# One stage of a two-block network: the decays' exponentials joined, and a product moved from GpSimd to VectorE

**Profiler page.** How to read it: one execution, slowest core, us unless ns; L and a number is a source line. 1 busy time by engine, 2 the same in 40 slices (tenths; PEclk the granted TensorE clock), 3 DMA queues, 4 the chain that set the end, 5 groups by cost and what they waited for, 6 DMA issues and landing times.

```text
span 2832.5 us, 43562 instructions
## 1 busy us (share of the span) xinstructions
PE 2704.3 (95%) x17753; PEld 1962.7 (69%) x17753; DVE 1689.9 (60%) x2221; ACT 657.0 (23%) x1141; POOL 206.1 (7%) x219
## 2 busy tenths in 40 slices
PE   5899798999999999999989999999989999999998
PEld 4455455888878878888745555565667788788887
DVE  7678776555447665554465656654365575655554
ACT  4133443111010021110133333332341211211102
POOL 2000141000000010000031111110000000100001
PEclk8999899999999999999999999999999999999999
DMA  7476402333333333333211121111123333233332
GB/s 248 121 234 211 130 23 67 97 96 90 100 92 89 90 88 89 97 94 95 80 40 34 36 56 41 34 56 57 43 56 84 96 105 117 69 93 94 96 96 74
DMA packets 393994, 255.53 MB, mean 90 GB/s; under 512 B 19879, under 2 KB 376832, under 8 KB 393728
## 3 DMA queue, kind: packets, MB, share of 16 engines
q1 hardware_dynamic: 390256, 243.63, 29.2%
q0 software_dynamic: 2320, 5.11, 0.6%
q10 hardware_dynamic: 1280, 4.78, 0.4%
HBM read 250.60 MB, written 2.10 MB: 89 GB/s over the span
## 4 chain that ended last, share of the span: by engine, by line
PE 83%; DVE 3%; issue 1%; ACT 1%; POOL 0%; DVEq 0%; ACTq 0%; POOLq 0%
PE PS L833 15%; PE PS L832 15%; PE PS L834 15%; PE PS L1588 5%; PE PS L848 3%; PE PS L849 3%; PE PS L847 3%; PE PS L1563 3%; PE PS L1677 1%; PE PS L1569 1%; PE PS L1793 1%; PE PS L1373 1%; PE PS L1454 1%; PE PS L1815 1%; PE PS L1703 1%
## 5 line engine op out<-in xcount | busy, mean ns | idle before, releaser
L858 DVE CAST WH<-W 128x1024 fp32r<-128x1024 f32 x304 | 213.3, 702 | 418.4 <-PE PS L834 372.4
L833 PE MATMUL PS<-XNL,WH 128*128 128x512 f32 x960 | 381.7, 398 | 0.0
L860 DVE TENSOR_TENSOR WL<-W,WH 128x1024 fp32r<-128x1024 f32 x304 | 374.5, 1232 | 10.4
L832 PE MATMUL PS<-HH,WH 128*128 128x512 f32 x672 | 262.1, 390 | 0.2 <-DVE HL L2886 0.2
L834 PE MATMUL PS<-HH,WL 128*128 128x512 f32 x672 | 261.5, 389 | 0.0
L833 PE MATMUL PS<-HL,WH 128*128 128x512 f32 x672 | 261.5, 389 | 0.0
L833 PEld LDWEIGHTS PS<-XNL,WH 128*128 128x128 f32 x960 | 180.8, 188 | 41.6 <-issue 0.5
L834 PE MATMUL PS<-XNH,WL 128*128 128x512 f32 x512 | 202.1, 395 | 0.0
L832 PE MATMUL PS<-XNH,WH 128*128 128x512 f32 x512 | 200.0, 391 | 0.0
L832 PE MATMUL PS<-XN2H,WH 128*128 128x512 f32 x448 | 178.0, 397 | 11.4 <-issue 7.5
L834 PE MATMUL PS<-XN2H,WL 128*128 128x512 f32 x448 | 177.4, 396 | 0.0
(11 more groups left out here) (507 smaller groups left out, 4676.5 us busy)
## 6 DMA issues: line engine op xcount, KB each, us to landing
ARENA<-in_ada_w SPq DMA_DIRECT2D x80, 512.0 KB, 5.1
W<-in_ffn_w SPq DMA_DIRECT2D x64, 512.0 KB, 4.0
W<-in_w_in SPq DMA_DIRECT2D x51, 512.0 KB, 4.1
W<-in_ffn_w_gate SPq DMA_DIRECT2D x44, 512.0 KB, 3.8
W<-in_ffn_w_up SPq DMA_DIRECT2D x44, 512.0 KB, 3.8
W<-in_ffn_w_down SPq DMA_DIRECT2D x32, 512.0 KB, 4.1
W<-in_sc_w_in SPq DMA_DIRECT2D x24, 512.0 KB, 3.8
W<-in_ada_w SPq DMA_DIRECT2D x16, 512.0 KB, 4.9
```

The lines of the kernel that those rows point to most:

```text
L832: nc.tensor.matmul(dst, WH[:, h, c], hi(k), start=(start and k == 0), stop=False)
L833: nc.tensor.matmul(dst, WH[:, h, c], lo(k), start=False, stop=False)
L858: nc.vector.tensor_copy(WH[:, h, :], W[:, s, 0:D]).then_inc(parted, 1)
L860: nc.vector.tensor_tensor(WL[:, h, :], W[:, s, 0:D], WH[:, h, :], ALU.subtract).then_inc(freed[s], 1)
```

**Timings so far.**

| what | value |
|---|---|
| time, median of 3 runs | 2838.55 us (2834.31 to 2838.98) |
| profiled execution | 2834.31 us, its span 2832.5 us |
| busy over the span | TensorE 95%, VectorE 60%, ScalarE 23%, GpSimd 7% |
| the scan's four passes | from about 344 to 430 us of the span |
| 363 to 383 us, 20.00 us long | TensorE busy 20.00, VectorE 15.82, ScalarE 7.44, GpSimd 9.99; granted clock 1.00 |
| starts of the second `inside` block in the chain, by pass | 359.36, 379.95, 400.53 and 422.83 us |

**Reference program.**

```python
def segsum_exp(a):
    l = a.shape[-1]
    mask = jnp.tril(jnp.ones((l, l), dtype=bool))
    return jnp.exp(jnp.where(mask, a[..., :, None] - a[..., None, :], -jnp.inf))

def ssd_scan(xs, dt, a, bm, cm, h0):
    ...
    a_cs = jnp.cumsum(dtc * a.astype(f32).reshape(g, e), axis=2).transpose(0, 3, 4, 1, 2)
    xdt = x * dtc[..., None]
    cb = jnp.einsum('bclgn,bcsgn->bcgls', cc, bc)
    y_diag = jnp.einsum('bcgls,bgecls,bcsgep->bclgep', cb, segsum_exp(a_cs), xdt)
    decay_to_end = jnp.exp(a_cs[..., -1:] - a_cs)
    states = jnp.einsum('bclgn,bgecl,bclgep->bcgepn', bc, decay_to_end, xdt)
    chunk_decay = jnp.exp(a_cs[..., -1]).transpose(3, 0, 1, 2)

    def step(h, inp):
        dcy, st = inp
        return h * dcy[..., None, None] + st, h
    ...
    y_off = jnp.einsum('bclgn,bgecl,cbgepn->bclgep', cc, jnp.exp(a_cs), h_in)
    y = (y_diag + y_off).reshape(b, t, nh, p)
    return y.astype(xs.dtype), h_final.reshape(b, nh, p, n)
```

**Patch.** Four things change inside the scan. The product CE moves from GpSimd to VectorE, between the products MSSD and the differences. The difference is now formed on VectorE in full: four `tensor_scalar` operations of 128x128, each subtracting one chunk's own sum and taking the minimum with zero, take the place of one 128x512 `tensor_tensor` minimum. The exponential on ScalarE needs no bias any more, so one activation of 128x512 takes the place of four of 128x128. The negated sums (one 128x96 operation ahead of the passes) are dropped, and GpSimd's passes become a hardware loop.

```diff
--- before.py
+++ after.py
@@ -494,18 +494,18 @@
         zs_act = prog("zs_act", "silu")
         cv_dve = prog("cv_dve", " ".join(f"a{j} b{j} c{j}" for j in range(XBC_TILES)))
         cv_act = prog("cv_act", " ".join(f"s{j}" for j in range(XBC_TILES)))
-        dt_dve = prog("dt_dve", "skip neg abs u d r ru corr pos sp dt dta acs less tot wdt")
+        dt_dve = prog("dt_dve", "skip neg abs u d r ru corr pos sp dt dta acs tot wdt")
         dt_act = prog("dt_act", "aexp e l dte dcy")
         ss_pe = prog("ss_pe", " ".join(f"tx{c}" for c in range(NA)) + " tb0 tb1 cb0 cb1 acs tot")
         ss_act = prog("ss_act", "tx0 tx2 tx4 tb0 tb1")
         ss_dve = prog("ss_dve", "tx1 tx3 tx5 cb0 cb1")
-        sl_pool = prog("sl_pool", "b d0 d1 d2 d3 ce0 ce1 ce2 ce3", loop=True)
+        sl_pool = prog("sl_pool", "b d0 d1 d2 d3", loop=True)
         sl_pe = prog("sl_pe", "st f2 f3 h0 y", loop=True)
         rp_pe, rp_dve = prog("rp_pe", "f0 f1", loop=True), prog("rp_dve", "df0 df1", loop=True)
         sl_act = prog("sl_act", "ea0 l0 ea1 l1 ea2 l2 ea3 l3", loop=True)
         xw_dve = prog("xw_dve", " ".join(f"x{d}{i}" for i in range(NPAIR) for d in range(2)))
-        sl_dve = prog("sl_dve", "xdt0 xdt1 m0 df2 m1 df3 "
-                      "f_c0 b_c1 f_0 b_3 f_1 b_2 f_2 b_1 f_3 b_0 m2 m3 h0 h1 y gy", loop=True)
+        sl_dve = prog("sl_dve", "xdt0 xdt1 m0 ce0 df2 m1 ce1 df3 "
+                      "f_c0 b_c1 f_0 b_3 f_1 b_2 f_2 b_1 f_3 b_0 m2 ce2 ce3 m3 h0 h1 y gy", loop=True)
         ada2_dve = prog("ada2_dve", "g1 g2 g3")
         gn_act = prog("gn_act", "sq0 sq1 root0 sq2 sq3 root1")
         ho_pe = prog("ho_pe", "o0 o2 o4 o6")
@@ -1076,7 +1076,7 @@
 
             pool.wait_ge(dt_dve.sem, dt_dve.done("dta"))
             pool.wait_ge(ss_act.sem, ss_act.done("tb1"))
-            for i in range(NPAIR):
+            with pool.Fori(0, NPAIR) as i:
                 pool.wait_ge(sl_pe.sem, sl_pe.before("st", i))
                 nc.gpsimd.tensor_copy(BPAIR, BTOK[:, :, ds((i // 2) * HEAD, HEAD)]).then_inc(sl_pool.sem, sl_pool.step("b"))
                 for q in range(4):
@@ -1088,12 +1088,6 @@
                     nc.gpsimd.tensor_tensor(
                         DIAG[:, q % 2, :, :], mid(const["tri_b" if d else "tri_f"], NT),
                         DT["dta"][:, d, 0:NT, ds(i * 2 + e, 1)].broadcast_to([P, NT, P]), ALU.mult).then_inc(sl_pool.sem, sl_pool.step(f"d{q}"))
-                pool.wait_ge(sl_pe.sem, sl_pe.before("y", i))
-                for q in range(4):
-                    pool.wait_ge(sl_act.sem, sl_act.done(f"ea{q}", i))
-                    nc.gpsimd.tensor_tensor(
-                        CE[0:HEAD, q, :], BC0[0:HEAD, 1, ds(i // 2, 1), 0:T].rearrange("p a t -> p (a t)"), EACS[0:HEAD, q % 2, :],
-                        ALU.mult).then_inc(sl_pool.sem, sl_pool.step(f"ce{q}"))
             for st in (norm_ffn[0], norm_sc, norm_ffn[1], norm_mix2):
                 scaled_pool(pool, st, SQ_MIX2)
             for k in range(1, KD - 1):
@@ -1416,7 +1410,6 @@
 
                     d, e = divmod(q, 2)
                     h = slice(e * HEAD, (e + 1) * HEAD)
-                    pe.wait_ge(sl_pool.sem, sl_pool.done(f"ce{q}", i))
                     for c in range(NT):
                         t = slice(c * P, (c + 1) * P)
                         mm = nc.tensor.matmul(bank[5][h, t], HT[0:HEAD, d, c, h], CE[0:HEAD, q, t], start=False, stop=(d == 1 and c == NT - 1))
@@ -2206,14 +2199,11 @@
                     act.wait_ge(summed.sem, summed.done(f"f{q}", i))
                     act.wait_ge(differed.sem, differed.done(f"df{q}", i))
                     if q < 2:
-                        act.wait_ge(sl_pool.sem, sl_pool.before(f"ce{q + 2}", i))
+                        act.wait_ge(sl_dve.sem, sl_dve.before(f"ce{q + 2}", i))
                     else:
-                        act.wait_ge(sl_pool.sem, sl_pool.done(f"ce{q - 2}", i))
+                        act.wait_ge(sl_dve.sem, sl_dve.done(f"ce{q - 2}", i))
                     nc.scalar.activation(EACS[0:HEAD, q % 2, :], bank[q % 2][0:HEAD, :], ACT.Exp).then_inc(sl_act.sem, sl_act.step(f"ea{q}"))
-                    for c in range(NT):
-                        t = slice(c * P, (c + 1) * P)
-                        own = nc.scalar.activation(DIFF[:, q % 2, t], DIFF[:, q % 2, t], ACT.Exp, bias=DT["neg"][:, q // 2, c, ds(i * 2 + q % 2, 1)])
-                    own.then_inc(sl_act.sem, sl_act.step(f"l{q}"))
+                    nc.scalar.activation(DIFF[:, q % 2, :], DIFF[:, q % 2, :], ACT.Exp).then_inc(sl_act.sem, sl_act.step(f"l{q}"))
                     if q == 1 and i:
                         group_square(i - 1)
                 if i == 2:
@@ -2667,7 +2657,6 @@
             dve.wait_ge(ss_pe.sem, ss_pe.done("tot"))
             nc.vector.tensor_copy(fl("acs"), bank[3][:, 0:96]).then_inc(dt_dve.sem, dt_dve.step("acs"))
             dve.wait_ge(dt_dve.sem, dt_dve.done("acs"))
-            ts(fl("neg"), fl("acs"), -1.0, None, ALU.mult).then_inc(dt_dve.sem, dt_dve.step("less"))
             tt(fl("corr"), bank[3][:, 96:192], fl("acs"), ALU.subtract).then_inc(dt_dve.sem, dt_dve.step("tot"))
             dve.wait_ge(dt_dve.sem, dt_dve.done("tot"))
             dve.wait_ge(dt_act.sem, dt_act.done("dcy"))
@@ -2706,8 +2695,10 @@
                     d, e = divmod(q, 2)
                     summed, signal = (rp_pe, rp_dve) if q < 2 else (sl_pe, sl_dve)
                     dve.wait_ge(summed.sem, summed.done(f"f{q}", n))
-                    tt(DIFF[:, q % 2, :].rearrange("p (c t) -> p c t", t=P), bank[q % 2].rearrange("p (c t) -> p c t", t=P),
-                       DT["acs"][:, d, 0:NT, ds(n * 2 + e, 1)].broadcast_to([P, NT, P]), ALU.min).then_inc(signal.sem, signal.step(f"df{q}"))
+                    for c in range(NT):
+                        t = slice(c * P, (c + 1) * P)
+                        ins = ts(DIFF[:, q % 2, t], bank[q % 2][:, t], DT["acs"][:, d, c, ds(n * 2 + e, 1)], 0.0, ALU.subtract, ALU.min)
+                    ins.then_inc(signal.sem, signal.step(f"df{q}"))
 
                 def decayed(q):
 
@@ -2715,6 +2706,11 @@
                     dve.wait_ge(sl_act.sem, sl_act.done(f"l{q}", i))
                     tt(MSSD[:, q, :, :], DIFF[:, q % 2, :].rearrange("p (c t) -> p c t", t=P),
                                    CBM[:, ds(i // 2, 1), d, :, :].rearrange("p a c t -> p (a c) t"), ALU.mult).then_inc(sl_dve.sem, sl_dve.step(f"m{q}"))
+
+                def rows(q):
+
+                    dve.wait_ge(sl_act.sem, sl_act.done(f"ea{q}", i))
+                    tt(CE[0:HEAD, q, :], BC0[0:HEAD, 1, ds(i // 2, 1), 0:T].rearrange("p a t -> p (a t)"), EACS[0:HEAD, q % 2, :], ALU.mult).then_inc(sl_dve.sem, sl_dve.step(f"ce{q}"))
 
                 if i == 0:
                     diff(0)
@@ -2723,6 +2719,7 @@
                     tt(XDT[:, d, :, :].rearrange("p c (e x) -> p c e x", e=2), xt[:, 0:NT], pair("dt", d, 0, NT), ALU.mult).then_inc(sl_dve.sem, sl_dve.step(f"xdt{d}"))
                 for q in range(2):
                     decayed(q)
+                    rows(q)
                     dve.wait_ge(sl_dve.sem, sl_dve.done(f"m{q}", i))
                     diff(q + 2)
 
@@ -2749,6 +2746,8 @@
                     state(f"f_{c + 1}", 0, c + 1, c, c, f"f_{c}")
                     state(f"b_{2 - c}", 1, 2 - c, 3 - c, 3 - c, f"b_{3 - c}")
                 decayed(2)
+                rows(2)
+                rows(3)
                 decayed(3)
                 if i == NPAIR - 1:
                     group_factor(0)
```

**Outcome.** New time over old: 1.0057, so slower.

| | before | after |
|---|---|---|
| median | 2838.55 us (5 runs, 2834.31 to 2841.79) | 2853.93 us (5 runs, 2843.42 to 2856.80) |
| ratio | | 1.0057, 95% interval 1.0029 to 1.0086: slower, by more than 0.2% |
| profiled execution's span | 2832.5 us | 2853.0 us |
| busy: VectorE, ScalarE, GpSimd | 1689.9, 657.0, 206.1 us | 1700.4, 647.7, 186.4 us |
| mean granted clock | 0.982 | 0.977 |

The change costs 16 us by the ratio. Busy time says nothing of it: VectorE has 10.5 us more, ScalarE and GpSimd less. One further execution of the changed kernel, in none of the medians, took 2873.46 us at a mean granted clock of 0.931.

What follows compares the result with a forecast made beforehand. TensorE was taken to bound the scan's passes, VectorE's path nearly so. A loss of 0.8 us per pass, 3.2 over four, less 0.2 for the negation, gave +3.0 us: 2841.5 us, range 2835 to 2848.

Steps and rivals of the forecast that it cites:

- within 0.2%: Whole kernel: the time stays within 0.2% of the kernel before, chance 0.70, against 0.08 for faster and 0.22 for slower.
- Where it acts, and the mechanism: Scan passes: TensorE is the bound, VectorE's path from output to states nearly so; work taken off GpSimd and ScalarE frees nothing.
- The size of the path's growth: VectorE's path in each scan pass: net +1.0 us, less 0.65 us of slack, about 0.4 us of new stall.
- two CE products: VectorE's path ahead of the recurrence: two products at about 0.68 us, the uncontended time, so +1.4 us.
- two differences, four operations each: VectorE's path: four small operations of some 0.24 us replace one of 0.69, twice, so +0.5 us.
- output product, freed from GpSimd: VectorE's path: the output product, stretched to 1.65 us beside GpSimd, falls to about 0.7, so -0.9 us.
- slack before: Scan pass: states end at 379.30 us, the second inside block waiting for them starts at 379.95, about 0.65 us.
- up to 1 us: Scan pass: GpSimd's next diagonals run earlier, beside the moved products, and may stretch them by up to 1 us.
- The dropped negation: Ahead of the scan's passes: leaving out the negation saves 0.2 us.
- The sum over four passes: Scan: 0.8 us lost per pass, 3.2 us over four.
- what follows the scan: Everything after the scan: unchanged.
- The strongest way to the other side: Scan: products stretched to 1.3 us, small differences of 0.35 us, over 2 us lost per pass, about 2848 us; slower had 0.22.

**Why the prediction was wrong.**

The prediction was 2841.5 us, +3.0 us, with 2835 to 2848 as its range and "within 0.2%" as the likeliest case; measured were 2853.93 us and +0.57% (0.29 to 0.86%), and on a second occasion +0.36% (0.22 to 0.49%).

**Where it acts, and the mechanism: right.** It said that in the scan's passes TensorE sets the pace, that VectorE has one path, from the output of a pass through products and differences to the recurrence's states, that nearly sets it too, and that the change makes this path longer while what it takes off GpSimd and ScalarE frees nothing. The longer path of VectorE, for whose end TensorE now waits (1.63 us in the second pass, nothing before), is the main cause of the outcome. With every operation of the change kept, and all four groups of TensorE's filler matmuls placed ahead of its wait for the states where two had stood ahead and two behind, the time was that of the kernel before (ratio 0.9995, 0.9986 to 1.0005), with VectorE's path still at 12.76 us. With a delay of 2.3 us put on that path and nothing of the change, the passes took 22.26 us each as in the changed kernel (22.29), and the time rose by 0.26% (0.15 to 0.38%).

**The size of the path's growth: wrong, 1.0 us (up to 2.0 with contention) in the forecast, from which it took 0.8 us of stall per pass; 2.2 us measured, with a stall of 1.6 us and a pass 1.7 us longer.** Its sum had two products, two differences and a faster output product on the path, less the slack. By terms:

| term on the path | forecast | measured |
|---|---|---|
| two CE products | +1.4 | +1.9 (0.56 and 1.37) |
| two differences, four operations each | +0.5 | +0.9 (1.04 for four, where one had 0.61 and 0.60) |
| output product, freed from GpSimd | -0.9 | -0.96 (duration 1.65 to 0.69) |
| wait for the running sum | none | +0.4 |
| net | +1.0 | +2.2 |
| slack before | 0.65 | about 0.5 |

The measured terms go from the start of one operation to the start of the next, since these overlap by some 0.08 us: from the start of a product MSSD to the start of the difference behind it were 0.71 and 0.72 us before, and 1.66 (0.39 of it the wait) and 2.09 us after.

The second CE product is the term that was most mis-sized. It took 1.53 us beside GpSimd's diagonal products and 0.68 where it ran alone. The forecast had named this as "up to 1 us" and then counted only 0.4 us of it: GpSimd, relieved of its own products, starts the next pass's diagonals just there, 5.1 us behind the start of the path and not 9.7 as before. So the change moved the contention from a product at the head of the path to one in its middle. The Trainium skill, "SBUF — State Buffer", section "Who interferes with whom", says that a VectorE instruction with two SBUF inputs contends with a GpSimd instruction that reads SBUF, that their shared ports are an exclusive lock, and that the order of issue decides which of the two waits. The trace agrees: the first product started 0.13 us before GpSimd's copy and took 0.68 us while the copy took 0.91, where it took 0.49 beside the recurrence in the kernel before; the second started behind a diagonal product of GpSimd, ended 0.55 us after it, and took 1.53. The differences, which read PSUM, took 1.13 and 1.11 us with and without GpSimd beside them.

The small differences were priced from a 128x96 operation on SBUF of 0.21 us, at 0.24 us each; from PSUM with 128 columns each has a duration of 0.34 us, and in a row they start every 0.26 us. That is close to the price. The rest of the miss is that the operation they replaced was counted with its duration, 0.69 us, while it held the chain for 0.61.

The dropped negation was booked at -0.2 us; TensorE's wait just ahead of the passes was 0.12 us shorter (1.75 against 1.87 us).

**A rule that the forecast lacked.** Between the states and the next output TensorE has work that does not change: with the delay alone the pass took 22.26 us and VectorE's path 12.73, which leaves 9.53. So a pass takes the VectorE path plus 9.53 us once that exceeds 20.58. For the changed kernel that gives 12.75 + 9.53 = 22.28, and 22.29 was measured; with the products moved but the old differences 12.32 + 9.53 = 21.85, measured 21.85; with the small differences but the CE products on GpSimd 11.40 + 9.53 = 20.93, measured 20.93. Only where VectorE makes the first two products behind the recurrence does it fall short (11.41 + 9.53 = 20.94, measured 21.14), since there TensorE waits for those products as well, 0.12 us ahead of the border block. The loop through two engines, not either one's busy time, is the bound.

**The sum over four passes: 3.2 us in the forecast, 6.0 us measured** where no half-clock stretch came in; the stalls were 1.64 us in three passes and 0.74 us in the last. That alone would have given about +6 us, 0.2%.

**Left out altogether: what came on top of the stalls.** First, the lower clock. In one execution of the changed kernel TensorE's granted clock fell to half behind the stalls of the first and the third pass, at 3.3 us each; in another execution the same stalls brought none, nor did those made by the delay (0.40, 1.61, 1.61 and 1.91 us). That stalls of 1.6 us cause it is therefore not shown; it is shown only that it can fall there. Executions without a profile point the same way: those of the changed kernel at 2852 to 2857 us had a mean granted clock of 0.975 to 0.977, those at 2843 to 2846 us 0.979 or 0.980. Second, the feed-forward stages: the forecast had what follows the scan unchanged, and the change does not touch them. From 530 to 710 us, the page's times by stretch of the kernel before and of the changed one (us, then busy time and count of each engine):

```profile
530.00:710.00 180.00, 180.00 (x781) 146.42 (x780) 105.11 (x132) 30.55 (x40) 0.00 (x0) 1.00 0.33 95
```

```profile
530.00:710.00 180.00, 180.00 (x773) 144.83 (x772) 102.74 (x128) 30.55 (x40) 0.00 (x0) 1.00 0.32 94
```

TensorE is busy all through and at full clock in both, but gets 773 matmuls done in place of 781, 1% fewer. Between 438 and 1266 us this cost the changed kernel 5.1 us, in both of its profiled executions. Why is open. The kernel with the delay alone does not settle it: it got 780 matmuls done here, as the kernel before, but from 1061 to 1250 us 811 where the kernel before had 820. Besides, the kernel before was profiled once, in an execution of 2834.31 us, 4 us below its median, so it is not shown that its usual execution has the faster pace. So against that one profile, 6 us were lost to the stalls, some 5 in stages that the change does not touch, and 6.6 to half clock in one profiled execution of two. How the 10 to 16 us of the medians divide is shown for the stalls alone, though the whole loss was gone in the kernel without them.

**The strongest way to the other side** was named: products of 1.3 us and differences of 0.35 us, over 2 us per pass, 2848 us. The truth lay between it and the forecast in the products (about 0.6 and 1.4 us on the chain) and in the pass (1.7 us more), and next to the forecast in the small differences (0.26 us). Its 2848 us was nearer to the time and still too low, since it too counted the passes alone.

**What to carry to other kernels.**

When work moves to an engine, follow the loop that closes through it: its path plus the work that the bound engine still has to do behind the wait. Where that sum passed the old pace here, each microsecond more on the path cost a full one per pass, though VectorE was busy for only 60% of the span. Ask also what the relieved engine will now start earlier and beside which operation. And before taking such a change back, look for filler on the bound engine that can stand ahead of the wait: here one reordering of matmuls gave back all of 0.36 to 0.57%.

**What the runs showed of the hardware beside that.**

The matmul's pace in the feed-forward stages has two levels. Averaged over a stage, it took 0.2311 or 0.2333 us from start to start, with TensorE at full clock and no idle time, and in none of the eight profiled executions anything between; each held one level through a whole stage. The kernel before had the lower in three stages (515 to 700, 880 to 975 and 1061 to 1250 us), the changed kernel the higher in all three, twice; the others had each a mixture. The two long stages differ by about 1.8 us each between the levels, the short one by 0.9, in kernels whose changes lie far from them. Whether the level belongs to the program or to the execution is open, as only the changed kernel was profiled twice.
